# Scale folded into head 0's weights, four row tiles loaded earlier, and head 0's units in another order

## The edit

The order of the modulation pieces changes: pieces 0 to 3 hold only scales (two feature tiles each), pieces 4 to 7 only shifts. Head 0's k, q and z weights are multiplied by the scale (wkq, wz). The rows are transposed one tile at a time (eight kt in one PSUM bank) and copied without scale and shift to xnT (rows 0 to 7) or into hxT (rows 8 to 11). k and q of blocks 0 and 1, k of block 2, and z of blocks 0 and 1 are computed from those; what the shift adds to them (a column for each half, kqz, from 48 matmuls of one column, pe_bias) is added in the rotation or in the Silu. Rows 8 to 11 load after piece 3 and before pieces 4 to 7; rows 12 to 17 after piece 7. The remaining hxT tiles are made by dve_rows, act_rows, dve_rows2 and act_rows2. v of blocks 0 and 1 comes after the shifts. q of blocks 2 and 3 becomes filler of head 0's back sweep, in place of the four z units that are made at the start, and the rotations of q of blocks 2, 3 and 1 are multiplied by VectorE between the state updates of that sweep. Squares are rooted in pairs of tiles from tile 8 on.

```diff
     def pe_start(pe):
+        for t in range(8):
+            pe_xtk(pe, t)
         pe_mod(pe, 0)
-        pe_xtk(pe, 0)
-        for kt in range(8):
-            if kt < 7:
-                pe_mod(pe, kt + 1)
-            pe_first(pe, kt)
-        pe_pair0(pe, 1, "q")
+        pe_first(pe, 0)
+        for j in range(1, 4):
+            pe_mod(pe, j)
+            pe_first(pe, 2 * j - 1)
+            pe_first(pe, 2 * j)
+        pe_first(pe, 7)
+        pe_q1(pe)
+        for t in range(3):
+            pe_zraw(pe, t)
+        for t in range(8, 12):
+            pe_xtk(pe, t)
+        pe_mod(pe, 4)
+        pe_zraw(pe, 3)
+        pe_mod(pe, 5)
+        pe_k2(pe)
+        pe_mod(pe, 6)
+        pe_mod(pe, 7)
+        pe_bias(pe)
         pe_v0(pe, 0)
-        pe_xtr(pe, 2, 0)
         pe_v0(pe, 1)
-        pe_xtr(pe, 2, 1)
-        pe_pair0(pe, 2, "k")
-        pe_pair0(pe, 2, "q")
         pe_v0(pe, 2, [0])
-        pe_xtr(pe, 3, 0)
-        pe_xtr(pe, 3, 1)
+        for t in range(12, 16):
+            pe_xtr(pe, t)
         pe_v0(pe, 2, [1])
-        pe_pair0(pe, 3, "k")
-        pe_pair0(pe, 3, "q")
+        pe_k3(pe)
         pe_v0(pe, 3, [0])
-        pe_xtr(pe, 4, 0)
-        pe_xtr(pe, 4, 1)
+        for t in range(16, 18):
+            pe_xtr(pe, t)
         pe_v0(pe, 3, [1])
         pe_ctx0(pe, 0)
         pe_ctx0(pe, 1)
...
     def pe_mod(pe, j):
         if j == 0:
             pe.wait_ge(sc_done.sem, sc_done[0])
+            pe.wait_ge(xn_done.sem, xn_done[7])
...
     def pe_first(pe, kt):
-        src = hxd_done if kt in hx_dve[0] else hxa_done
-        pe.wait_ge(src.sem, src[0, kt])
-        if kt < 7:
-            pe_xtk(pe, kt + 1)
+        pe.wait_ge(ab_done.sem, ab_done["weights", kt // 2])
         for b, s in ((0, "k"), (0, "q"), (1, "k")):
...
-                last = pe.matmul(ps[pair_bank(0, b, s) + half][:], wh[:, w, kt, half * 128:(half + 1) * 128],
-                                 hxT[:, kt, b * 512:(b + 1) * 512], start=(kt == 0), stop=(kt == 7))
+                last = pe.matmul(ps[pair_bank(0, b, s) + half][:], wkq[:, w, kt, half * 128:(half + 1) * 128],
+                                 xnT[:, kt, b * 512:(b + 1) * 512], start=(kt == 0), stop=(kt == 7))
             if kt == 7:
                 last.then_inc(qk_mm.sem, 1)
+        pe.matmul(ps[6][:], wkq[:, 0, kt, 0:128], xnT[:, kt, 512:1024], start=(kt == 0), stop=(kt == 7))
...
+    def pe_fill0(pe, n, i):
...
+        if n < 4:
+            w, half, b = 0, n % 2, 2 + n // 2
+        else:
+            w, half, b = 3, n // 2 - 2, 2 + n % 2
...
     def dve_back(dve, h):
...
             dve_sb(dve, h, c)
             if c in (11, 7):
                 dve_kb(dve, h, (c - 7) // 4)
+            if h == 0 and c in (15, 14):
+                dve_rope_half(dve, 0, 2, "q", 15 - c)
+            if h == 0 and c in (10, 9):
+                dve_rope_half(dve, 0, 3, "q", 10 - c)
+            if h == 0 and c in (4, 3):
+                dve_rope_half(dve, 0, 1, "q", 4 - c)
...
# VectorE's order in the start, after the first eight tiles
+        dve_wz(dve)
+        dve_xb(dve, 8)
+        dve_xb(dve, 9)
+        dve_xn(dve, 8)
+        dve_xn(dve, 9)
+        dve_xb(dve, 10)
+        dve_xb(dve, 11)
+        dve_xn(dve, 10)
+        dve_xn(dve, 11)
+        dve_shift(dve, 4)
+        dve_rows(dve, 0)
+        dve_shift(dve, 5)
+        dve_rows(dve, 2)
+        dve_shift(dve, 6)
+        dve_shift(dve, 7)
+        dve_rows(dve, 4)
+        dve_rows(dve, 6)
+        dve_bias(dve)
         dve_rope(dve, 0, 0, "k")
         dve_rope(dve, 0, 1, "k")
...
# GpSimd's loads (software queue)
-        pool.wait_ge(d_xs[2].sem, d_xs[2][2])
-        pool_wm(pool, 0)
+        pool.wait_ge(d_xs[3].sem, d_xs[3][3])
         pool_wh(pool, 0, 1)
         pool_wh(pool, 0, 0)
-        for j in range(1, 8):
+        for j in range(4):
+            pool_wm(pool, j)
+        pool_wh(pool, 0, 3)
+        pool.wait_ge(d_xs[1].sem, d_xs[1][9])
+        for j in range(4, 8):
             pool_wm(pool, j)
         pool_wh(pool, 0, 2)
...
# SyncE's loads of rows
-        sp.wait_ge(mod_mm.sem, mod_mm[5])
-        for t in range(8, 18):
+        sp.wait_ge(d_wm[3].sem, d_wm[3][3])
+        for t in range(8, 12):
+            sp_x(sp, t)
+        sp.wait_ge(d_wm[7].sem, d_wm[7][7])
+        for t in range(12, 18):
             sp_x(sp, t)
...
# the order of the pieces
-    pairs = [(8 + j, j) for j in range(8)] + [(16 + 2 * j, 17 + 2 * j) for j in range(4)]
+    pairs = ([(8 + 2 * j, 9 + 2 * j) for j in range(4)] + [(2 * j, 2 * j + 1) for j in range(4)]
+             + [(16 + 2 * j, 17 + 2 * j) for j in range(4)])
```

More of the change, by code:

```diff
@@ L94, in build @@
     kdec = m.take("kdec", [128, 8], F32)
+    kqz = m.take("kqz", [128, 6], F32)
+    bcb = m.take("bcb", [128, 8], BF16)
     cdec = m.take("cdec", [128, 2, 8], F32)
@@ L149, in build @@
     steps = m.take("steps", [128, 2, 128], F32)
+    last_at = m.off
+    xs_last = m.take("xs8", [128, D], F32)
     m = Cursor(nc, ring_at + 2 * 8192)
@@ L155, in build @@
     xs += [m.take(f"xs{i}", [128, D], F32) for i in range(4, 8)]
[L156 to L159, removed]
+    xs.append(xs_last)
+    zst = Cursor(nc, misc_at + 15360).take("zst", [128, 4, 512], F32)
+    m = Cursor(nc, rtmp_at)
+    wm = [m.take(f"wm{i}", [128, 2, 8, 128], BF16) for i in range(4)] * 2
+    raw = [Cursor(nc, ring_at + 8192 * (i + 1)).take(f"raw{i}", [128, 2, 512], F32) for i in range(2)]
+    m = Cursor(nc, ring_at + 3 * 8192)
+    wkq = m.take("wkq", [128, 2, 8, 256], BF16)
+    wz = m.take("wz", [128, 8, 256], BF16)
+    xnT = Cursor(nc, tb_at).take("xnT", [128, 8, 1024], BF16)
     m = Cursor(nc, ya_at + 8192)
-    wm = wm + [m.take(f"wm{i}", [128, 2, 8, 128], BF16) for i in range(8, 12)]
+    wm = wm + [m.take(f"wm{i}", [128, 2, 8, 128], BF16) for i in range(8, 10)]
+    m.off += 4096
+    wm.append(m.take("wm10", [128, 2, 8, 128], BF16))
+    wm.append(Cursor(nc, last_at).take("wm11", [128, 2, 8, 128], BF16))
     wU = Cursor(nc, rope_at).take("wU", [128, 8, D], BF16)
@@ L241, in build @@
     d_colv = ev("d_colv", [0], 16)
-    d_xs = [ev(f"d_xs{i}", [t for t in tiles if t % 8 == i], 16) for i in range(8)]
+    d_xs = [ev(f"d_xs{i}", [t for t in tiles if x_slot[t] == i], 16) for i in range(9)]
     d_wm = [ev(f"d_wm{j}", [j], 16) for j in range(12)]
@@ L396, in pe_hx, with pe_xtr @@
             pe.wait_ge(hxd_done.sem, hxd_done[b, on_dve[-1]])
[L397 to L415, removed]
+        if len(on_dve) < 4:
+            pe.wait_ge(hxa_done.sem, hxa_done[b, 4 * p + 3])
+    def pe_xtr(pe, t):
+        b = t // 4
+        if t == 12:
+            pe.wait_ge(rope_mul.sem, rope_mul[0, 2, "k", 1])
+            pe.wait_ge(v_out.sem, v_out[0, 0, 1])
+        elif t == 16:
+            pe_hx(pe, 3, 1)
+        pe.wait_ge(xb_done.sem, xb_done[t])
+        for kt in range(8):
             bank, at = xtr_bank(b, kt)
[L417 to L420, removed]
+            at += t % 4 * 128
+            tr = pe.transpose(psb(bank)[:, at:at + 128], xb[t % 8][:, kt * 128:(kt + 1) * 128], ident[:])
+            if kt % 4 == 3 and t in (15, 17):
+                tr.then_inc(xtr_done.sem, 1)
     def pe_mod(pe, j):
@@ new lines, in pe_k2, with pe_bias @@
+    def pe_k2(pe):
+        pe.wait_ge(xn_done.sem, xn_done[11])
+        for half in range(2):
+            last = group(pe, ps[2 + half][:], [(wkq[:, 1, kt, half * 128:(half + 1) * 128], hxT[:, kt, 1024:1536])
+                                               for kt in range(8)])
+        last.then_inc(qk_mm.sem, 1)
+    def pe_bias(pe):
+        pe.wait_ge(ab_done.sem, ab_done["shift", 7])
+        for i in range(6):
+            w, half = (1, 0, 3)[i // 2], i % 2
+            last = group(pe, ps[7][:, 32 + i:33 + i],
+                         [(wh[:, w, kt, half * 128:(half + 1) * 128], bcb[:, kt:kt + 1]) for kt in range(8)])
+        last.then_inc(mod_mm.sem, 1)
@@ L468, in pe_pair0 @@
                 for kt in range(4 * i, 4 * i + 4):
-                    last = pe.matmul(ps[bank + half][:], wh[:, w, kt, half * 128:(half + 1) * 128],
-                                     hxT[:, kt, b * 512:(b + 1) * 512], start=(kt == 0), stop=(kt == 7))
+                    last = pe.matmul(ps[half][:], wh[:, 1, kt, half * 128:(half + 1) * 128],
+                                     hxT[:, kt, 1536:2048], start=(kt == 0), stop=(kt == 7))
         last.then_inc(qk_mm.sem, 1)
@@ L476, in pe_v0 @@
             pe.wait_ge(d_wh[2].sem, d_wh[2][0])
+            pe_hx(pe, 0, 1)
+        elif b == 2 and 0 in halves:
+            pe_hx(pe, 2, 1)
         for j in halves:
[L478 to L481, removed]
+            if b == 0 and j == 0:
+                pe.wait_ge(raw_out.sem, raw_out["z3"])
+            elif b == 0:
+                pe.wait_ge(ab_done.sem, ab_done["bias"])
+            elif b < 3 and j == 0:
+                pe.wait_ge(rope_mul.sem, rope_mul[0, b - 1, "k", 1])
+            elif b == 3:
```

(107 more changed lines are left out.)

307 lines of the change are left out of this document (193 added, 114 removed).

## The computation

```python
def ada_modulation(cond, w_mod, b_mod):
    m = jax.nn.silu(cond) @ w_mod + b_mod
    return jnp.split(m, 3, axis=-1)               # shift, scale, gate

sh_x, sc_x, gt_x = ada_modulation(c[:, None, :], w_mod[l], b_mod[l])
hx = rms_norm(x, norm_g[l]) * (1.0 + sc_x) + sh_x
hc = rms_norm(ctx, norm_g[l]) * (1.0 + sc_c) + sh_c
px = split_columns(hx @ w_in[l])                  # q, k, v, z_a, u, v_g, z_b, g_a, g_b
...
qh, kh = axial_rope(qh), axial_rope(kh)           # t1*cos - t2*sin, t1*sin + t2*cos
ret_f = retention_scan(qh, kh, vh, lg_f, state_f, True)
ret_b = retention_scan(qh[:, :, ::-1], kh[:, :, ::-1], vh[:, :, ::-1], lg_b, state_b, False)[:, :, ::-1]
y_a = head_group_norm(ret_f + ret_b, ret_norm_g).astype(dtype) * jax.nn.silu(z_a)
```

## Where the time went without the edit

| | before |
|---|---|
| time, median of 3 runs | 821.23 us (821.0 to 822.2) |
| the profiled execution: its own time, its span | 823.87 us, 822.1 us |
| spans of the 8 cores | 818.7 to 822.1 us |
| TensorE busy | 772.1 us, 94% |
| VectorE, ScalarE, GpSimd busy | 440.6 us, 413.0 us, 324.8 us |
| TensorE busy from 150 us to the end | 662.11 of 672.00 us |
| TensorE busy by stretches of 10 us from 20 to 110 us | 1.61, 6.98, 7.46, 9.19, 6.82, 9.95, 9.42, 8.96, 9.95 us |
| DMA share, 20 to 60 us | 1.00 to 1.05 |
| VectorE busy, 110 to 120 us | 6.79 us |

### Profiler output for the unedited kernel

One profiled execution on the slowest core, in us unless ns is written; L12 is line 12 of the kernel. 1 busy time (PEld: TensorE's weight loads), 2 busy tenths in 40 slices (PEclk: granted clock), 3 DMA queues, 4 the chain that ended last, 5 costly groups with the idle time before them and its releaser, 6 DMA issues.

```text
span 822.1 us, 14784 instructions; the slowest of 8 cores (818.7 to 822.1 us)
## 1 busy us (share of the span) xinstructions
PE 772.1 (94%) x4555; PEld 424.8 (52%) x4640; DVE 440.6 (54%) x747; ACT 413.0 (50%) x891; POOL 324.8 (40%) x415
## 2 busy tenths in 40 slices
PE   0488999999999999999999999999999999999997
PEld 0345656775766666655544445544444444444443
DVE  2247767787877879754524659951111111111676
ACT  6487576778667776876536663321111111111444
POOL 5024425842763467056613366524243412211000
PEclk9999999999999999999999999999999999999999
DMA  8999572225214312751057041001334122210596
GB/s 222 171 228 180 93 118 49 40 41 102 40 28 86 70 27 47 123 103 26 16 103 180 1 69 35 1 26 41 89 78 103 60 42 51 52 52 1 185 300 231
DMA packets 50075, 72.11 MB, mean 88 GB/s; under 512 B 36560, under 2 KB 36688, under 8 KB 48592
## 3 DMA queue, kind: packets, MB, share of 16 engines
q0 software_dynamic: 5760, 29.62, 20.9%
q1 hardware_dynamic: 44096, 41.29, 18.9%
q10 hardware_dynamic: 144, 0.26, 0.1%
HBM read 84.00 MB, written 8.40 MB: 112 GB/s over the span
## 4 chain that ended last, share of the span: by engine, by line
PE 88%; DMA 6%; ACT 2%; issue 1%; DVE 1%; POOL 1%; SPq 0%; ACTq 0%; DVEq 0%; POOLq 0%
PE ps L357 60%; PE ps L527 10%; PE ps L668 7%; PE ps L570 7%; DMA sb_wm<-wm 4%; DMA sb_xs<-x 3%; PE ps L587 2%; PE ps L634 2%; PE ps L757 1%; PE ps L469 1%; ACT sb_junk L807 1%; PE ps L418 0%; DVE sb_xb L1137 0%; POOL sb_wm L1474 0%; DVE sb_rtmp L1190 0%
## 5 line engine op out<-in xcount | busy, mean ns | idle before, releaser
L1434 DVE TENSOR_TENSOR sb_sga<-ps,sb_sga 128x512 f32<-128x512 f32 x32 | 22.1, 692 | 178.0 <-ACT sb_sgb L1098 178.0
L357 PE MATMUL ps<-sb_hxT,sb_w4s 128*128 128x512 bf16 x502 | 115.0, 379 | 0.5
L1097 ACT ACTIVATE sb_sga<-ps 128x512 f32<-128x512 f32 x32 | 19.1, 597 | 179.2 <-PE ps L357 179.2
L1633 POOL TENSOR_TENSOR sb_mT<-sb_sga,sb_sgb 128x512 bf16<-128x512 f32 x32 | 40.4, 1262 | 158.1 <-DVE sb_sgb L1435 158.1
L527 PE MATMUL ps<-sb_hxT,sb_wh 128*128 128x512 bf16 x361 | 86.6, 379 | 0.8
L357 PEld LDWEIGHTS ps<-sb_hxT,sb_w4s 128*128 128x128 bf16 x512 | 50.0, 98 | 60.2
L1498 POOL TENSOR_TENSOR sb_qfb<-sb_q,sb_qdec 128x256 bf16<-128x256 bf16 x64 | 43.0, 672 | 79.0 <-DVE sb_kS L1228 57.9
L1484 POOL TENSOR_TENSOR sb_k<-sb_rtmp 128x512 bf16<-128x512 f32 x32 | 41.3, 1309 | 82.6 <-DVE sb_rtmp L1190 82.6
L570 PE MATMUL ps<-sb_hxT,sb_wh 128*128 128x512 bf16 x246 | 62.2, 379 | 0.5
L357 PE MATMUL ps<-sb_wh,sb_hxT 128*128 128x256 bf16 x512 | 61.6, 275 | 0.4
L357 PE MATMUL ps<-sb_yaT,sb_w4s 128*128 128x512 bf16 x251 | 59.9, 379 | 0.3
(11 more groups left out here) (164 smaller groups left out, 1427.3 us busy)
## 6 DMA issues: line engine op xcount, KB each, us to landing
sb_xs<-x SPq DMA_DIRECT2D x32, 512.0 KB, 7.8
sb_wh<-wh POOLq DMA_DIRECT2D x16, 512.0 KB, 9.5
sb_w4s<-w POOLq DMA_DIRECT2D x8, 1024.0 KB, 9.5
y<-sb_xs SPq DMA_DIRECT2D x15, 512.0 KB, 3.8
sb_wm<-wm POOLq DMA_DIRECT2D x12, 512.0 KB, 20.0
sb_wst<-wout SPq DMA_DIRECT2D x8, 512.0 KB, 7.0
sb_wU<-wB POOLq DMA_DIRECT2D x1, 2048.0 KB, 16.6
sb_wV<-wB POOLq DMA_DIRECT2D x1, 2048.0 KB, 15.4
```

What stands on the lines that cost most here:

```text
L357: last = pe.matmul(out, l, r, start=(i == 0), stop=(i == len(pairs) - 1))
L1633: pool.tensor_tensor(out=mT[:, dtile, tb * 512:(tb + 1) * 512], in0=sga[n % 2][:], in1=sgb[n % 2][:], op=ALU.add).then_inc(m_done.sem, 1)
```

## On the chip

The kernel now needs 1.3% more time.

| | before | after |
|---|---|---|
| time, median | 821.27 us (821.0 to 822.2) | 832.33 us (830.9 to 833.1, and one of 871.1) |
| ratio, 95% interval | | 1.0127 [1.0107, 1.0147] |
| the profiled execution: its own time, its span | 823.87, 822.1 us | 833.1, 832.0 us |
| spans of the 8 cores | 818.7 to 822.1 us | 825.9 to 832.0 us |

The kernel became slower by 1.27% (10.4 us by the ratio).

The account below looks back on a forecast made before the run. The prediction took TensorE as the limit from about 100 us, with only the start's load waits to win. It summed 821.2 - 7.2 (start lead) + 2 (sweep loss) = 816.0 us, range 810.5 to 821.5.

Parts of the forecast that it names:

- That only the start has time to give: Whole kernel: from about 100 us TensorE is the limit and hardly idle, so time can only come from the start's load waits.
- That the wait for modulation pieces is filled: Start: TensorE's 31.2 us wait for modulation pieces, 22.5 before its first instruction, gets work that needs fewer loads.
- v of block 0 at 66 us, 8.7 us ahead: Start: v of block 0 begins at about 66 us as before, with 12.4 us more done against 3.65 us still to come.
- 1.5 us more waiting before the context matmuls: Start: VectorE's chain of k rotations, second scaling and rows 12 to 15 takes 1.5 us off the lead, leaving 7.2.
- 2 us lost in the sweep: Head 0's back sweep: three pairs of rotation halves on VectorE, at about 0.7 us each, lose 2 us.
- The way to a slower kernel that I named: VectorE limits the start, v of block 0 at 75 us, sweep stalls at every rotation half: about 825 us; slower, chance 0.09.

## Looking back

### Why the prediction was wrong

The kernel was forecast at 816.0 us (810.5 to 821.5) and took 832.33, 1.27% more than before. The main cause of the measured outcome is that two chains that had not bound TensorE now bind it, at about equal cost. In head 0's back sweep six rotation halves were put on VectorE between the state updates, and the sweep takes 21.5 us on every core in place of 17.8; with those multiplies cut to 32 of 512 columns it takes 18.0 to 18.6. In the start, TensorE reaches its first v unit 9.9 us later than before (69.2 against 59.3 us), with about 12 us more matmuls behind it, and then loses this lead and more to waits and half-rate matmuls, so that the sweep begins 3.8 us later on the typical core (the median of the eight) and 6.1 us on the slowest. On one chip, loading the context rows early took 1.4 us off the stretch between the v units and the context matmuls (29.0 against 30.4 us), and on another, with that done, cutting five of VectorE's rotation halves there to 32 columns brought the sweep forward by another 1.4 us. The sweep's part is shown by a run, the start's in part by runs and for the rest by the waits in the rows.

Point by point:

- **That only the start has time to give.** Right about the part behind it: from the scores of block 0 to the end 698.0 us before and 698.1 after. But the sweep ahead of the scores had time to lose.
- **That the wait for modulation pieces is filled.** Right in part: the 31.2 us of it became 4.5 us, but 16.4 us of waits for the first rows stand in their place. TensorE's idle time before v of block 0 fell from 34.6 to 26.8 us.
- **v of block 0 at 66 us, 8.7 us ahead.** Wrong by 3.2 us on the typical core and 5.6 on the slowest. I named what would hold it and did not add it up. From the first k matmul (31 us) TensorE's work up to there is 112 matmuls of 512 columns (24.2 us at the full rate) and 6.7 us of modulation, transposes and bias; an estimate from the rows at full rate, which ends at 62. To it came 4.5 us of waits, of which 2.5 for tile 10, whose root ScalarE takes only behind three copies of z, and twice 0.86 for VectorE's shift columns, and 2.5 us because some matmuls, the first of k and q above all, ran at half rate (4.6 us on the slowest core). The shift pieces did not hold it: the last had landed 1.3 us or more before its matmuls on every core. With the squares of rows 8 to 11 moved ahead of ScalarE's copies of q and z the 2.5 us wait went, but TensorE waited up to 3.6 us for the copies of q instead and v of block 0 started at 68.8 us; with three quarters of these rows left out besides, and the context rows early, it started at 66.5.
- **1.5 us more waiting before the context matmuls.** This step failed most. Behind v of block 0 there are 128 matmuls of 256 columns (3.65 us for 32), 16 of 512 (6.98 us for 32) and 48 transposes (0.89 us for 16): 14.6 + 3.5 + 2.7 = 20.8 us. The forecast left 25.3 us for them; they took 30.6 us typically and 32.7 on the slowest core, so that the term of 1.5 us should have been 6.8, and 8.9 on the slowest. The longest single wait, 3.4 to 4.8 us, is for the context rows, which I took as loaded; but the change lets them load only after tiles 12 and 13, whose buffers they use, and the second lands 9 to 12 us after its issue, beside three weight loads. With them in other buffers, and the weight loads kept away from the transposes of k, the ratio to before fell from 1.0127 to 1.0095. Cutting 6 us of VectorE's rotations there gave another 1.2 us of this stretch.
- **2 us lost in the sweep.** The mechanism was right, and so was the price of the first two pairs: 0.7 us each was forecast, 0.8 and 0.6 were lost. The third pair lost 2.3 us. I priced its multiplies like the others, 0.6 us apart, but they read copies of q from SBUF while GpSimd works on q, and the four took 3.8 us in place of 2.4. In all 3.7 us, not 2.
- **The clock, which the sum left out.** On the slowest core eight matmuls took 3.4 us where 1.7 is the full-rate time, and sixteen of 256 columns 3.4 for 1.8. Up to v of block 0 the half rate cost the typical core 2.5 us, as before the change (2.4), but the slowest 4.6, and that core started it 2.4 us behind the typical one. In the kernel with early context rows, filling three of the waits with matmuls that nobody reads left the typical core 6.3 us behind before in place of 7.8, each on its own chip, and no earlier by its span (825.9 against 825.6 us). So the half rate behind the waits is part of the gap to the slowest core and at most 1.5 us of the typical loss; the half rate of the first k and q matmuls was never removed, and what it costs was not measured.

The way to a slower kernel that I named, VectorE delaying v of block 0 to 75 us and stalling the sweep at every rotation half, came true in its second part: the sweep stalls at each pair, but VectorE cost TensorE 1.7 us of waits for shift columns ahead of v of block 0, which began at 69.2.

Close behind stands the transposed k. It was read at 103.5 to 106.3 us after and at 94.9 to 98.2 before, and in the kernel that waited for it the first state matmuls of the sweep (kvb) followed 1.6 us behind the read. That leaves 0.4 to 4.6 us, 1.6 typically, before it would have set the first kvb; this is worked out from the rows and was not run.

What stays open: what the typical core still loses in the start with early context rows and five rotation halves cut, where it is 6.0 us behind before on the same chip and 3.7 of them are the sweep's, and how the delay of the context rows divides between their buffer and the loads beside them. A back sweep without the rotations together with early context rows was not tried.

### What to carry to other kernels

Work moved ahead of a wait is worth only what the next input allows: list for the first instruction behind the moved work every load, square and copy it now needs, with their queue positions, and add a bound for each. A buffer chosen for a late load is a wait, and on a queue that is issued in order it is also a wait for everything behind it, here the transposes of k. A wait that gets another name in the profile has not been filled: compare all idle time up to the same mark. Inside a loop, price an instruction by where its operands lie and by who else works then.

### What the runs showed of the hardware

- **A small transfer behind large casting loads.** Transposes of k by DMA landed 2.4 us after issue at the least and up to 25.5 us after it when GpSimd issued three cast loads between 1.4 us before and 0.7 us after. With one such load just ahead the longest took 8.6 us, and with the others held until the transposes had landed the kernel went from 1.028 to 1.0095 of before. By the Trainium skill, DMA: Bandwidth & Descriptors, "Queues, rings and completion order", each DMA engine alternates between the queues at the grain of packets. No run here shows the turns themselves; the landing times are all that was measured.
- **VectorE beside GpSimd.** A multiply-add with two SBUF inputs took 0.75 us in the start stage and 1.38 us in the sweep while GpSimd added the rotated q; on 32 columns 0.24 and 0.88 us. In the start stage of core 5 one took 1.75 us, from 87.72 us, behind an addition of GpSimd that began at 87.28. On core 4 VectorE was first (90.14 us), kept its 0.75 us, and two additions of GpSimd from 90.37 us took 3.52 us in place of 2.50. The form with one input in PSUM stayed at 0.68 us. The Trainium skill, GPSIMD Engine Reference, "1. Specifications", says that the two engines contend when VectorE has two SBUF inputs; the traces agree.
- **Half rate behind short waits, and by core.** In the changed kernel the z unit behind a 2.5 us wait ran at 1.2 GHz on four cores of eight (3.0 to 3.6 us) and at 2.4 GHz on the others (1.9 us). The granted clock is 0.79 in the ten microseconds with that z unit on core 4, and 1.00 in ten of the sweep (stretch, its length, busy us of PE, PEld, DVE, ACT and POOL, granted clock, DMA share, GB/s):

```profile
30.00:40.00 10.00, 9.12 (x58) 4.04 (x59) 2.28 (x11) 9.96 (x37) 0.00 (x0) 1.00 1.03 166
...
60.00:70.00 10.00, 8.42 (x72) 4.07 (x70) 3.79 (x20) 4.09 (x4) 0.00 (x0) 0.79 0.83 247
...
110.00:120.00 10.00, 9.39 (x61) 5.03 (x59) 7.90 (x13) 7.16 (x13) 3.57 (x4) 1.00 0.94 163
```

- The two rates are those of the Trainium skill, TensorE: Matmul & The Clock Gate, Part 1, "What's actually happening". The granted clock read 1.00 from 30 to 40 us although the first k and q matmuls there ran 0.43 us apart, so that in the first stretch of this kernel the rows and not the column tell the rate.
